# One query per step, u products in eight parts, earlier pick exponentials, and 136 candidates for the dense picks

**Trace summary.** How to read it: one execution, slowest core, us unless ns; L and a number is a source line. 1 busy time by engine, 2 the same in 40 slices (tenths; PEclk the granted TensorE clock), 3 DMA queues, 4 the chain that set the end, 5 groups by cost and what they waited for, 6 DMA issues and landing times.

```text
span 1909.1 us, 20176 instructions
## 1 busy us (share of the span) xinstructions
PE 1708.2 (89%) x7114; PEld 1151.9 (60%) x7114; DVE 1200.0 (63%) x2712; ACT 328.0 (17%) x572; POOL 729.2 (38%) x656
## 2 busy tenths in 40 slices
PE   6999799988978985786989999899999899899997
PEld 3455578778555774564656665565666566566663
DVE  4633443543478885877875676666666766766665
ACT  3213123222121111432520010000100100100001
POOL 0001644633051121343644445335454454454443
PEclk9999799999989998898999999999999899999999
DMA  8000000005064342476789999998999999999997
GB/s 319 1 1 1 1 1 1 1 1 195 29 233 166 106 133 96 145 282 270 238 321 399 363 375 371 344 385 340 362 402 376 365 382 362 365 383 370 384 359 257
DMA packets 117412, 452.74 MB, mean 237 GB/s; under 512 B 11456, under 2 KB 16832, under 8 KB 108608
## 3 DMA queue, kind: packets, MB, share of 16 engines
q0 software_dynamic: 73856, 268.48, 38.0%
q1 hardware_dynamic: 43456, 182.98, 24.8%
HBM read 440.92 MB, written 10.49 MB: 236 GB/s over the span
## 4 chain that ended last, share of the span: by engine, by line
PE 36%; DMA 25%; DVE 18%; issue 11%; POOL 8%; ACT 2%; DVEq 1%; POOLq 0%; SPq 0%; ACTq 0%
DMA R<-in_peer_u,SMALL 24%; POOL R L1120 5%; PE PS L1616 5%; PE PS L760 4%; DVE H L1479 3%; PE PS L907 3%; PE PS L1657 3%; PE PS L1669 3%; PE PS L1682 2%; PE PS L915 2%; DVE R L1450 2%; PE PS L919 2%; PE PS L788 1%; DVE R L1440 1%; PE PS L1649 1%
## 5 line engine op out<-in xcount | busy, mean ns | idle before, releaser
L1120 POOL DMA_INDIRECT R<-in_peer_v,SMALL x256 | 308.7, 1206 | 672.3 <-DVE H L1479 396.9
L1682 PE MATMUL PS<-R,R1B 128*128 128x512 f32 x1024 | 467.1, 611 | 52.7 <-DVE R1B L1495 48.0
L1669 PE MATMUL PS<-MIXT,R 128*128 128x256 f32 x2048 | 452.9, 379 | 2.4 <-ACT MIXT L1127 2.4
L1669 PEld LDWEIGHTS PS<-MIXT,R 128*128 128x128 f32 x2048 | 389.1, 190 | 81.2 <-issue 31.5
L1682 PEld LDWEIGHTS PS<-R,R1B 128*128 128x128 f32 x1024 | 199.0, 196 | 287.8 <-issue 279.0
L1114 POOL DMA_INDIRECT R<-in_peer_u,SMALL x256 | 276.9, 1082 | 174.5 <-issue 75.3
L1479 DVE SCALAR_TENSOR_TENSOR H<-R,SMALL,H 128x1024 f32<-128x1024 f32 x208 | 267.0, 1284 | 17.9 <-DMA R<-in_peer_v,SMALL 15.3
L1450 DVE CUSTOM_DVE_ANT_1 R<-R,MIXT 128x1024 f32<-128x1024 f32 x128 | 156.7, 1225 | 187.6 <-DMA R<-in_peer_u,SMALL 187.1
L1450 DVE CUSTOM_DVE_ANT_0 R<-R,R1B 128x1024 f32<-128x1024 f32 x128 | 156.4, 1225 | 118.2 <-DMA R<-in_peer_u,SMALL 116.5
L1649 PE MATMUL PS<-R 128*128 128x128 f32 x512 | 77.8, 306 | 48.0 <-DVE R L1443 47.9
L1657 PE MATMUL PS<-R,MIXT 128*128 128x512 f32 x192 | 98.3, 637 | 23.6 <-ACT MIXT L1127 19.4
(11 more groups left out here) (268 smaller groups left out, 2028.4 us busy)
## 6 DMA issues: line engine op xcount, KB each, us to landing
R<-in_u_keys SPq DMA_DIRECT2D x64, 1024.0 KB, 8.0
R<-in_peer_v SPq DMA_DIRECT2D x64, 1024.0 KB, 8.8
R1A<-in_peer_wq SPq DMA_DIRECT2D x2, 4096.0 KB, 17.6
g_spill<-R1A SPq DMA_DIRECT2D x2, 4096.0 KB, 15.7
CONST<-g_spill SPq DMA_DIRECT2D x16, 512.0 KB, 11.2
R1A<-in_w_in SPq DMA_DIRECT2D x4, 1152.0 KB, 9.5
R1A<-in_w_out SPq DMA_DIRECT2D x2, 2048.0 KB, 10.1
R<-in_peer_u,SMALL POOLq DMA_INDIRECT x256, 7.9
```

Of the source, the lines that this page charges most:

```text
L1120: pool.indirect_dma_start(VR[s % VN], None, peer_v[0], bass.IndirectOffsetOnAxis(ap=EXPERT[(g - 1) % 3][:, s:s + 1], axis=0)) \
L1669: ins = mm(PS[:, 4 + n % 4, 2 * P * i:2 * P * (i + 1)], u[:, i, k, :], N2TD[:, k, :], start=k == 0, stop=k == KD - 1)
L1682: ins = mm(PS[:, 2 * c + half, :], w[:, i, c, :], vd[:, i, 512 * half:512 * half + 512], start=False, stop=n == PAIRS - 1 and i == 1)
```

**Starting point.**

| | before |
|---|---|
| median of 3 runs | 1913.01 us (1909.45 to 1919.91) |
| the profiled execution's own time | 1911.03 us |
| its span in the profile | 1909.1 us |
| TensorE (PE) busy | 1708.2 us, 89% |
| VectorE (DVE) busy | 1200.0 us, 63% |
| ScalarE (ACT) busy | 328.0 us, 17% |
| GpSimd (POOL) busy | 729.2 us, 38% |
| granted TensorE clock, mean | 0.956 |
| moved by the DMA | 452.74 MB, mean 237 GB/s |

**Reference program.**

```python
def peer_ffn(xn, w_q, sub_keys, u_tab, v_tab):
    q = (xt @ w_q).reshape(T, PEER_HEADS, 2, PEER_HALF)
    scores = jnp.einsum('thpd,hpnd->thpn', q, sub_keys).astype(F32)
    s_top, i_top = lax.top_k(scores, PEER_TOPK)                      # 16 of 128, twice
    cand = s_top[:, :, 0, :, None] + s_top[:, :, 1, None, :]         # 16 x 16 sums
    cand_idx = i_top[:, :, 0, :, None] * PEER_NKEYS + i_top[:, :, 1, None, :]
    f_s, f_i = lax.top_k(cand.reshape(T, PEER_HEADS, PEER_TOPK * PEER_TOPK), PEER_TOPK)
    experts = jnp.take_along_axis(cand_idx.reshape(T, PEER_HEADS, PEER_TOPK * PEER_TOPK), f_i, axis=-1)
    gates = jax.nn.softmax(f_s, axis=-1)
    ...
        hid = jax.nn.gelu(jnp.einsum('td,ted->te', xc, u_tab[ec]).astype(F32), approximate=False)
        return jnp.einsum('te,ted->td', (gc * hid).astype(vc.dtype), v_tab[ec])
```

**Modification.** Queries and scores are one per step, running into group 2; the last eight queries take heads 4 to 7 first. The exponentials of tile 2's picks are placed one step earlier on ScalarE. Each of the first four `hid` is cut into 8 parts of two matmuls, laid over steps 36 to 63. For the dense tiles the candidate sums are 16 (first key of half one with all 16) and 15 x 8 (the other keys with the first 8); the decoding turns such a rank back into a pair of indices with four more operations and two shifts changed.

```diff
@@ -49,12 +49,15 @@
 HALF = P // 2
 XH = 3
 AHEAD = 4
-HID_AT = [(2, 5), (2, 13), (3, 4), (3, 10)]
+HID_PARTS = 8
+HID_FROM, HID_TO = 2 * TOPK + 4, 4 * TOPK
+SHORT = TOPK + 8 * (TOPK - 1)
 SWEEP_FROM = (XH + 1) * TOPK
 PICKS = [(2, 0), (2, 1), (1, 0), (1, 1), (2, 2), (2, 3), (1, 2), (2, 4), (1, 3), (2, 5), (1, 4), (2, 6), (1, 5), (2, 7),
          (1, 6), (1, 7)]
 QUERIES = [("c", 0), ("c", 1), ("ab", 0), ("ab", 1), ("c", 2), ("ab", 2), ("ab", 3), ("ab", 4), ("c", 3)] \
-    + [("ab", j) for j in range(5, PH)] + [("c", j) for j in range(4, PH)] + [("d", j) for j in range(PH)]
+    + [("ab", j) for j in range(5, PH)] + [("c", j) for j in range(4, PH)] \
+    + [("d", (j + NH) % PH) for j in range(PH)]
 CONSTS = ["ident", "tri_f", "tri_b", "strict_f", "strict_b", "incl_f", "incl_b"]
 CONSTS += [f"off_{d}{l}" for d in "fb" for l in range(LEVELS)]
@@ -1012,6 +1015,7 @@
         PICKT = {2: sw(3 * P), 1: vw(3 * P)}
         RANKIJ = {2: VD[1][:, D + 384:D + 640].bitcast(U32), 1: vw(256).bitcast(U32)}
         RANKF = {2: VD[1][:, D + 640:D + 896], 1: vw(256)}
+        RANK8 = CAND[:, 0:P].rearrange("p (h k) -> p h k", k=TOPK)
         g_dram = g_spill.rearrange("p (f i t) -> p f i t", f=2, t=HALF)
         def tile_of(g):
@@ -1021,6 +1025,11 @@
             span = TOPK * (2 * PH + 1) - SWEEP_FROM
             return [n for n in range(PAIRS) if SWEEP_FROM + n * span // PAIRS == p]
+
+        def parts_at(p):
+
+            parts = AHEAD * HID_PARTS
+            return [n for n in range(parts) if HID_FROM + n * (HID_TO - HID_FROM) // parts == p]
         @block.sync
         def _(sp):
@@ -1233,22 +1242,18 @@
             for g in range(1, 2 * PH + 1):
                 for s in range(TOPK):
                     if g == 1:
-                        if 1 <= s < 12:
+                        if s:
                             scores(3 + s)
-                        if s < 12:
-                            queries(4 + s)
-                        else:
-                            scores(2 * s - 9)
-                            if s == 12:
-                                normed(3)
-                            queries(2 * s - 8)
-                            scores(2 * s - 8)
-                            queries(2 * s - 7)
-                        if s == 15:
+                        if s == 12:
+                            normed(3)
+                        queries(4 + s)
+                        if s == 14:
                             picked_gates(2)
                     if g == 2:
-                        if s == 0:
-                            scores(len(QUERIES) - 1)
+                        if s < 5:
+                            scores(19 + s)
+                        if s < 4:
+                            queries(20 + s)
                         if s == 3:
                             picked_gates(1)
                     if g <= XH:
@@ -1320,7 +1325,9 @@
                 v.scalar_tensor_tensor(out=N2[t], in0=shape(H[:, t, :]), scalar=n2r[:, t:t + 1], in1=shape(LN2B),
                                        op0=ALU.mult, op1=ALU.mult).then_inc(sem("n2"), 1)
-            def sixteen(t, h, besti):
+            def sixteen(t, h, besti, short=False):
+
+
                 sc = SCORES[t][:, 256 * h:256 * (h + 1)]
                 half = lambda ap, w: ap[:, NK * w:NK * (w + 1)]
@@ -1339,16 +1346,23 @@
                 for w in range(2):
                     v.max_index(s8(TOPI, w, 1), s8(TOPS, w, 1), half(SC2, w))
                 c3 = lambda ap: ap.rearrange("p (i j) -> p i j", i=TOPK)
-                v.tensor_tensor(c3(CAND), over_cols(TOPS[:, 0:TOPK], TOPK), over_rows(TOPS[:, TOPK:2 * TOPK], TOPK), ALU.add)
-                v.drain()
-                v.max(BEST[:, 0:8], CAND)
-                v.drain()
-                v.match_replace(CAND2, BEST[:, 0:8], CAND, LOWEST)
-                v.max_index(besti[:, 0:8], BEST[:, 0:8], CAND)
-                v.drain()
-                v.max(BEST[:, 8:16], CAND2)
-                v.drain()
-                v.max_index(besti[:, 8:16], BEST[:, 8:16], CAND2)
+                if short:
+                    v.tensor_scalar(CAND[:, 0:TOPK], TOPS[:, TOPK:2 * TOPK], TOPS[:, 0:1], None, ALU.add)
+                    v.tensor_tensor(CAND[:, TOPK:SHORT].rearrange("p (i j) -> p i j", j=8), over_cols(TOPS[:, 1:TOPK], 8),
+                                    over_rows(TOPS[:, TOPK:TOPK + 8], TOPK - 1), ALU.add)
+                else:
+                    v.tensor_tensor(c3(CAND), over_cols(TOPS[:, 0:TOPK], TOPK), over_rows(TOPS[:, TOPK:2 * TOPK], TOPK),
+                                    ALU.add)
+                cand, cand2 = (ap[:, 0:SHORT if short else TOPK * TOPK] for ap in (CAND, CAND2))
+                v.drain()
+                v.max(BEST[:, 0:8], cand)
+                v.drain()
+                v.match_replace(cand2, BEST[:, 0:8], cand, LOWEST)
+                v.max_index(besti[:, 0:8], BEST[:, 0:8], cand)
+                v.drain()
+                v.max(BEST[:, 8:16], cand2)
+                v.drain()
+                v.max_index(besti[:, 8:16], BEST[:, 8:16], cand2)
             def top_experts(g):
@@ -1380,7 +1394,7 @@
             def pick(t, h):
                 dve.wait_ge(sem("scores"), QUERIES.index(("ab", h)) + 1)
-                sixteen(t, h, RANK[t][:, TOPK * h:TOPK * (h + 1)])
+                sixteen(t, h, RANK[t][:, TOPK * h:TOPK * (h + 1)], short=True)
                 v.tensor_copy(KEYF[t][:, 32 * h:32 * (h + 1)], TOPI)
                 ins = v.tensor_scalar(PICK[t][:, GP + TOPK * h:GP + TOPK * (h + 1)], BEST, BEST[:, 0:1], None,
                                       ALU.subtract)
@@ -1392,10 +1406,16 @@
                 ij = RANKIJ[t].rearrange("p (h w k) -> p h w k", w=2, k=TOPK)
                 rank = RANK[t].rearrange("p (h k) -> p h k", k=TOPK)
-                v.tensor_scalar(ij[:, :, 0, :], rank, 4, None, ALU.logical_shift_right)
-                v.tensor_scalar(ij[:, :, 1, :], rank, TOPK - 1, None, ALU.bitwise_and)
+                v.tensor_scalar(ij[:, :, 0, :], rank, 3, None, ALU.logical_shift_right)
+                v.tensor_scalar(ij[:, :, 1, :], rank, 7, None, ALU.bitwise_and)
                 v.drain()
                 v.tensor_copy(RANKF[t], RANKIJ[t])
+                v.drain()
+                ijf = RANKF[t].rearrange("p (h w k) -> p h w k", w=2, k=TOPK)
+                v.tensor_scalar(RANK8, ijf[:, :, 0, :], 1.0, 8.0, ALU.is_equal, ALU.mult)
+                v.drain()
+                v.tensor_tensor(ijf[:, :, 1, :], ijf[:, :, 1, :], RANK8, ALU.add)
+                v.tensor_scalar(ijf[:, :, 0, :], ijf[:, :, 0, :], 1.0, 0.0, ALU.subtract, ALU.max)
                 v.drain()
                 for hh in range(2):
                     o3 = DEC.rearrange("p (k j) -> p k j", j=TOPK)
@@ -1658,17 +1678,21 @@
                              start=r == 0, stop=r == TOPK * XH - 1)
                 ins.then_inc(sem("v_sum"), 1)
-            def hid(n):
-
-                pe.wait_ge(*since(f"u_keys{n % 2}", 16 * (n // 2 + 1)))
-                if n >= 4:
-                    pe.wait_ge(*since("geld", n - 3))
+            def hid(n, part=None):
+
+                if not part:
+                    pe.wait_ge(*since(f"u_keys{n % 2}", 16 * (n // 2 + 1)))
+                    if n >= 4:
+                        pe.wait_ge(*since("geld", n - 3))
                 u = UD[n % 2].rearrange("p (i k j) -> p i k j", i=2, k=KD)
-                for i in range(2):
-                    for k in range(KD):
-                        ins = mm(PS[:, 4 + n % 4, 2 * P * i:2 * P * (i + 1)], u[:, i, k, :], N2TD[:, k, :],
-                                 start=k == 0, stop=k == KD - 1)
-                ins.then_inc(sem("hid_mm"), 1)
+                steps = [(i, k) for i in range(2) for k in range(KD)]
+                if part is not None:
+                    steps = steps[2 * part:2 * part + 2]
+                for i, k in steps:
+                    ins = mm(PS[:, 4 + n % 4, 2 * P * i:2 * P * (i + 1)], u[:, i, k, :], N2TD[:, k, :],
+                             start=k == 0, stop=k == KD - 1)
+                if steps[-1] == (1, KD - 1):
+                    ins.then_inc(sem("hid_mm"), 1)
             def gather_v(n):
@@ -1715,28 +1739,24 @@
             for g in range(1, XH + 1):
                 for s in range(TOPK):
                     if g == 1:
-                        if 1 <= s < 12:
+                        if s:
                             score(3 + s)
-                        if s < 12:
-                            query(4 + s)
-                        else:
-                            score(2 * s - 9)
-                            if s == 12:
-                                normed(3, 16)
-                            query(2 * s - 8)
-                            score(2 * s - 8)
-                            query(2 * s - 7)
+                        if s == 12:
+                            normed(3, 16)
+                        query(4 + s)
                     if g == 2:
```

(10 more changed lines are left out.)

**Predicted.** TensorE and VectorE were taken to limit in turns, transfers the sweep behind 958 us. 23 − 9 + 3 = 17 us, less perhaps 1 us for the u load: 1913 − 16, near 1896 us, range 1884 to 1908 us.

**After the run.** Faster: a run takes 1.4% less time than it did.

The changed kernel takes 1890.12 us (median of 4 runs, 1882.21 to 1890.83) beside 1916.46 us for the kernel before in the same comparison: a ratio of 0.9855 with a 95% interval of 0.9811 to 0.9900, 26 us less. Timed a second time, on another chip, it took 1882.62 us beside 1918.37 us, a ratio of 0.9821 (0.9793 to 0.9849), 36 us less.

What follows compares the result with a forecast made beforehand.

Steps and rivals of the forecast that it cites:

- VectorE waits for exponentials that stand behind the last query: Before the spreading: VectorE stood still 22.1 us at the pick sums; first spread tile possible near 735 us, 23 us earlier.
- Moved queries give back 9 us of the 23 us in the first steps of the spreading: First four spreading steps: TensorE has about 8 us of work each against VectorE's 4.6 us, giving back an estimated 9 us.
- the two terms: Up to and into the spreading: the 23 us earlier start, less the 9 us given back by moved queries.
- Parts in place of blocks are worth about 3 us: Spreading: a 6.91 us u product in eight parts no longer holds up v sums and spread tiles, about 3 us.
- The shorter lists count for nothing: Dense picks: 0.65 us saved a pick, 10 us over 16; only 2 us counts, and extra decoding takes it back.
- The sweep moves forward nearly whole: Behind 958 us: the sweep, bound by transfers with DMA busy at nine tenths, should move forward nearly whole.
- The other side, 1917 us, with a sweep that does not use its earlier start: Sweep bound by gathered rows, first pairs delayed by u load and queries, ending near 1917 us; within 0.5% had chance 0.18.
- The microsecond booked for the later fifth u load: Start of the sweep: the fifth u load lands together with the first v loads, costing perhaps 1 us.

**Why the prediction was right in its direction and range, and where its sum missed.**

The measured outcome is 26 us less in the first timing (1916.5 to 1890.1 us, ratio 0.9855) and 36 us less in the second (1918.4 to 1882.6 us, ratio 0.9821). Two causes of about equal size make it. The first is that the exponentials of tile 2's picks no longer stand behind the last query copy on ScalarE: with nothing but their place changed, the kernel of before fell by 20.0 us (95% interval about 14 to 27 us), and with the whole new order of queries by 20.4 us. The second is that the first four u products are made in parts of two matmuls: that alone took 18.5 us (about 11 to 25 us) from the kernel of before. Both together, with the old lists of 256 sums, took 34.1 us (1916.0 to 1881.9 us).

- **VectorE waits for exponentials that stand behind the last query.** Right. The wait of 22.1 us vanished, and the copy ahead of the spreading starts at 735.0 us where it started at 757.4 us; 735 us was forecast. The Trainium skill, "PSUM — Partial Sum Buffer", section "Engine vs sequencer instructions", calls the queues of ScalarE and VectorE strict first-in first-out; the trace agrees: VectorE stood idle for the exponentials from 719.0 us, and they ran at 740.75 us, behind the last query copy at 740.47 us. Put ahead of the eight copies of queries and scores of the last two steps they ran at 718.39 us, which was worth 20 us.
- **Moved queries give back 9 us of the 23 us in the first steps of the spreading.** Too much was taken off. With the order alone changed the kernel fell by 20.4 us where the two terms gave 14 us. The last v sum moved 21.6 us (959.2 to 937.6 us) for a start of the spreading 22.9 us earlier (757.4 to 734.5 us): most of the delay was absorbed. The moved queries made VectorE wait 5.9 us in two of the first steps, where 9 us were put down; it waited 1.9 us less for TensorE and 2.7 us less for u rows later on, so 1.3 us were left at the end of the stage. The move of the queries in itself, beyond the exponentials, brought nothing that can be measured in the time (20.4 beside 20.0 us): without it the spreading starts 9.4 us later and has no wait in its first steps, and the last v sum is 3.0 us later.
- **Parts in place of blocks are worth about 3 us.** This is the term that missed: 18.5 us alone, and 13.7 us on top of the new order (1895.6 to 1881.9 us, both with 256 sums). The forecast named what a block holds up, the v sums and the spread tiles, but gave its 3 us without a row. A block of 6.9 us on TensorE is longer than one whole step of VectorE (4.4 us), and only two spread tiles can lie ready: VectorE filled both and stood still, 22.7 us in five waits in the kernel of before, 21.9 us of them behind the four blocks, and 4.6 us with the parts alone. VectorE is the limit of this stretch (busy for 161.5 us before and 161.3 us with the parts alone) and does not get the time back. A part fits: TensorE's two spread tiles and its v sum take 3.5 us of a step, a part 0.9 us. The row was there before the change: in the list of waits of the kernel of before, the first instruction of a spread tile on VectorE (L1440) waited 22.7 us for TensorE's use of one (L1649) in five pieces.
- **The shorter lists count for nothing.** Right. A maximum fell from 428 to 303 ns, 125 ns less. The saved work was 0.57 us a pick where 0.65 us was counted: 7.5 us over the 13 picks between the first v sum and the pick sums (VectorE busy for 101.9 us with the short lists, 109.4 us with 256 sums). From the first v sum to the pick sums it is 126.9 us with the short lists and 127.9 us with 256 sums, and the time with 256 sums is the same (ratio 0.9824 beside 0.9821). VectorE spent most of the saved 7.5 us waiting for gathered rows, 10.0 us and not 4.8 us, and the longer decoding cost 0.6 us. The Trainium skill, "VectorE: DVE Perf Modes", gives the engine's clock as 0.96 GHz in "Specifications"; at one element per cycle 120 elements fewer would be 125 ns, an estimate from that page, and the trace agrees.
- **The sweep moves forward nearly whole.** Right as far as the medians tell. With 256 sums put back in the changed kernel the last v sum came 33.5 us earlier and the median fell by 34.1 us. In the first profiled executions of the changed kernel and the one before, the last v sum moved 37.5 us and the span 28.8 us. The stretch behind the last v sum lasted between 948 and 964 us in the eight profiled executions of all kernels, and single executions of one kernel lay up to 24 us apart (1888.2 to 1911.9 us with the exponentials alone moved), so one profile cannot show whether a few microseconds were given back there. That the first timing of the changed kernel lies 7.5 us above the second is within that spread (the intervals of the two ratios overlap) and has no cause that these runs show. The microsecond booked for the later fifth u load was not tested.
- **The other side, 1917 us, with a sweep that does not use its earlier start.** Did not come: every kernel whose last v sum came 18 us or more earlier took 18 to 36 us less.

The forecast gain was 17 us in the stage and 16 us in the time. With the runs' own terms it is 20 us for the exponentials and 14 to 18 us for the parts, 34 to 39 us, of which 26 and 36 us were measured. The first timing fell into the range; the second, 1882.6 us, lies below its lower end of 1884 us, mostly because of the term for the parts, and for some 6 us because too much was taken off for the moved queries.

**What to carry to other kernels.**

When a small operation feeds the engine that sets the pace, look at what stands ahead of it in its own engine's stream: moving one exponential of 0.30 us ahead of eight copies, each of which waited for TensorE, was worth 20 us, as much as the whole rearrangement of the queries. When a filler job runs on the partner of a pacing engine behind a buffer of two, cut it so that one piece fits into the partner's slack of each step; a piece longer than one step of the pacing engine shows up as that engine's wait, and the list of waits of the pacing engine gives its price before anything is built (22.7 us here, of which 18.1 us went). Shortening an engine's own work brings nothing where it then waits for rows.

**What the runs showed of the hardware.**

The granted clock of TensorE followed its idle time, and more idle time went with a lower clock. The kernel before and, below it, the changed kernel, in the stretches ahead of the start of the spreading (stretch and its length; busy us and count of each engine, granted clock, DMA share, GB/s):

```profile
697.00:740.00 43.00, 38.55 (x294) 34.34 (x295) 20.44 (x63) 6.45 (x18) 5.78 (x7) 1.00 0.30 97
740.00:758.00 18.00, 3.19 (x15) 1.81 (x14) 15.80 (x16) 2.75 (x6) 1.65 (x1) 0.75 0.10 30
```

```profile
697.00:718.00 21.00, 18.52 (x126) 15.08 (x126) 19.18 (x65) 3.37 (x10) 3.96 (x5) 1.00 0.43 147
718.00:735.60 17.60, 9.45 (x71) 8.06 (x70) 16.63 (x19) 2.94 (x6) 3.32 (x3) 0.90 0.27 90
```

While it stood nearly idle (3.19 us busy of 18) the mean clock was 0.75, and it was 0.80 in the 28 us behind that; with 9.45 us of work in the last 17.6 us ahead of the spreading it was 0.90, and 0.90 in the 34 us behind that. The matmuls right behind such a stall are slower. In the kernel before, after 16.63 us of idle time (start us, us, what):

```profile
760.78 3.78 PE L1649 MATMUL PS<-R 128*128 128x128 f32 x16 [16.63 <-DVE R L1443]
764.37 2.85 PE L1657 MATMUL PS<-R,MIXT 128*128 128x512 f32 x4
767.05 1.95 PE L1649 MATMUL PS<-R 128*128 128x128 f32 x16
```

From 760.7 to 764.4 us the granted clock was 0.50, its 1.2 GHz level, and the 16 matmuls of two spread tiles took 3.78 us; from 767 to 769 us it was 1.00, its 2.4 GHz level, and they took 1.95 us. The v sum between took 2.85 us and the next one 1.88 us. That makes an estimated 2.8 us at the start of the spreading. The changed kernel stalls there too (10.22 us) and pays nearly as much: 3.78 us for the first spread tiles and 2.05 us for the v sum behind them, an estimated 2.0 us more than at the upper level. So of the gain at this place under 1 us is the clock's; no run separates its part elsewhere.
